# Multiplying constants into an unused bank between dependent steps of a two-network transformer kernel

## The edit

A function `busy` multiplies two constant tiles (the identity as weights, the first 256 columns of the constants as moving data) into a bank whose earlier content has been read, some number of times. Nothing reads the products. It is called before each of the 284 steps of the heads, once, into `m.acc[0]`; 11 times after the mean over the output of each mixer and each feed-forward network of the first network; 6 times before the second network's first product; and 6 times before its feed-forward network. The latter three go into `m.sb[1]`.

```diff
+    def busy(bank, free, times):
+        if free is not None:
+            e.wait_ge(*c.at(*free))
+        for _ in range(times):
+            e.matmul(bank[:, 0:2 * P], m.ident, m.CO[:, 0:2 * P], start=True, stop=True)
+    def busy_at_scores(times):
+        busy(m.sb[1], ("sb_free", *state["sb"][1]) if state["sb"][1] else None, times)
...
         e.matmul(m.misc[:, :], m.const("mean", P), m.tmp[1], start=False, stop=True).then_inc(*c.up("mean_done", ("om", r)))
+        busy_at_scores(11)
...
     for k in range(KT):
         mean_of_x(4, k)
+    busy_at_scores(6)
     three_chunks(*(chunk(("z", z), m.HH, m.HL, ready=h_ready("mix2")) for z in range(3)))
...
     for what, *which in MIXER_ORDER:
+        busy(m.acc[0], ("acc_free", *state["acc"][0]), 1)
         mixer(what, *which)
...
     e.matmul(m.misc[:, :], m.const("mean", P), m.SQA, start=True, stop=True).then_inc(*c.up("mean_done", ("om", 4)))
+    busy_at_scores(6)
     three_chunks(*(chunk(name, m.HH, m.HL, ready=h_ready("ffn2")) for name in (("gate2", 0), ("val2", 0), ("gate2", 1))))
```

## The program it belongs to

```python
for l in range(2):                                   # first network
    h = rms_norm(x, g_pre_mix[l]); z = h @ w_in[l]
    y_attn = band_attention(q, k, v, sink) @ w_attn_proj[l]
    y_conv = (cb * short_conv(cc * cx, conv_w[l])) @ w_conv_proj[l]
    mix = (sigmoid(ga) * y_attn + sigmoid(gb) * y_conv) @ w_out[l]
    x = x + rms_norm(mix, g_post_mix[l])
    h = rms_norm(x, g_pre_ffn[l])
    f = (silu(h @ w_gate[l]) * (h @ w_up[l])) @ w_down[l]
    x = x + rms_norm(f, g_post_ffn[l])
h = rmsnorm(x, norm_mix_g) * (1 + sc_a) + sh_a       # second network
# four heads each of: difference of two softmaxes, forgetting attention,
# stick-breaking attention, sparse attention (compressed, selected, window)
mixed = concat([o_a, o_b, o_c, o_d]) @ w_out
x = x + gt_a * mixed
h = rmsnorm(x, norm_ffn_g) * (1 + sc_m) + sh_m
x = x + gt_m * conv_ffn(h, w_up, conv_w, conv_b, w_down)
```

## Where the time went without the edit

| what | before |
|---|---|
| median of 3 runs | 2867.72 us |
| profiled execution, its own time | 2859.98 us |
| profiled execution, span | 2858.1 us |
| mean granted TensorE clock | 0.947 |
| TensorE busy | 2642.4 us, 92% of the span |
| TensorE weight loads | 2013.8 us, 70% |
| VectorE busy | 1432.3 us, 50% |
| ScalarE busy | 930.5 us, 33% |
| GpSimd busy | 164.7 us, 6% |
| TensorE's share of the chain that ended last | 77% |

### Profiler output for the unedited kernel

One profiled execution on the slowest core, in us unless ns is written; L12 is line 12 of the kernel. 1 busy time (PEld: TensorE's weight loads), 2 busy tenths in 40 slices (PEclk: granted clock), 3 DMA queues, 4 the chain that ended last, 5 costly groups with the idle time before them and its releaser, 6 DMA issues.

```text
span 2858.1 us, 29493 instructions
## 1 busy us (share of the span) xinstructions
PE 2642.4 (92%) x11163; PEld 2013.8 (70%) x11163; DVE 1432.3 (50%) x2654; ACT 930.5 (33%) x1585; POOL 164.7 (6%) x112
## 2 busy tenths in 40 slices
PE   8999999988899999999998889989977677899999
PEld 6666788667688666678866668866764444688887
DVE  5666455555533566655555554353334646455532
ACT  3344322322222324432332223234333334333321
POOL 0000000111110000000011111000000000100000
PEclk9999999999999999999999999999967777999999
DMA  4212333233333221223323333323210000123332
GB/s 141 67 60 63 102 119 116 67 118 114 114 104 103 74 74 60 65 85 118 117 74 111 111 111 111 103 74 126 81 52 1 0 1 0 60 96 96 99 112 92
DMA packets 67211, 242.17 MB, mean 85 GB/s; under 512 B 7510, under 2 KB 7766, under 8 KB 67072
## 3 DMA queue, kind: packets, MB, share of 16 engines
q1 hardware_dynamic: 65088, 234.44, 25.3%
q0 software_dynamic: 832, 3.75, 0.4%
q10 hardware_dynamic: 1152, 2.10, 0.2%
HBM read 238.12 MB, written 2.13 MB: 84 GB/s over the span
## 4 chain that ended last, share of the span: by engine, by line
PE 77%; DVE 9%; ACT 5%; DMA 4%; issue 3%; POOL 1%; POOLq 0%; DVEq 0%; SPq 0%; ACTq 0%
PE bank L394 22%; PE bank L396 21%; PE bank L395 21%; DMA WR<-in_weights 4%; DVE MP L1335 3%; ACT WH L791 2%; PE bank L493 2%; PE bank L516 2%; PE bank L719 1%; POOL CV L1927 1%; PE bank L505 1%; PE bank L411 1%; PE bank L690 1%; PE bank L481 1%; PE bank L676 1%
## 5 line engine op out<-in xcount | busy, mean ns | idle before, releaser
L394 PE MATMUL bank<-HH,WH 128*128 128x512 f32 x2088 | 878.3, 421 | 34.2 <-DVE HL L1263 24.6
L396 PE MATMUL bank<-HH,WL 128*128 128x512 f32 x2088 | 828.5, 397 | 0.0
L395 PE MATMUL bank<-HL,WH 128*128 128x512 f32 x2088 | 827.1, 396 | 0.0
L1237 DVE TENSOR_TENSOR WL<-WR,WH 128x1024 fp32r<-128x1024 f32 x393 | 489.1, 1245 | 566.7 <-ACT WH L791 566.5
L791 ACT ACTIVATE WH<-WR 128x1024 fp32r<-128x1024 f32 x393 | 414.3, 1055 | 825.4 <-PE bank L396 487.5
L394 PEld LDWEIGHTS bank<-HH,WH 128*128 128x128 f32 x2088 | 401.0, 192 | 167.6 <-issue 89.3
L395 PEld LDWEIGHTS bank<-HL,WH 128*128 128x128 f32 x2088 | 401.3, 192 | 93.5 <-issue 18.1
L396 PEld LDWEIGHTS bank<-HH,WL 128*128 128x128 f32 x2088 | 399.4, 191 | 87.3
L396 PE MATMUL bank<-FH,WL 128*128 128x512 f32 x528 | 205.4, 389 | 0.0
L394 PE MATMUL bank<-FH,WH 128*128 128x512 f32 x528 | 205.4, 389 | 0.0
L395 PE MATMUL bank<-FL,WH 128*128 128x512 f32 x528 | 205.4, 389 | 0.0
(11 more groups left out here) (295 smaller groups left out, 2900.3 us busy)
## 6 DMA issues: line engine op xcount, KB each, us to landing
WR<-in_weights SPq DMA_DIRECT2D x441, 512.0 KB, 3.6
xT<-in_x SPq DMA_DIRECT2D x8, 256.0 KB, 7.0
out_x<-xT ACTq DMA_DIRECT2D x8, 256.0 KB, 3.8
WINN<-bias_vectors POOLq DMA_DIRECT2D x1, 1824.0 KB, 8.1
WIND<-bias_vectors POOLq DMA_DIRECT2D x1, 1024.0 KB, 10.6
AUX<-in_aux SPq DMA_DIRECT2D x1, 768.0 KB, 9.1
AUX<-in_aux POOLq DMA_DIRECT2D x1, 384.5 KB, 4.0
WIND<-bias_vectors POOLq DMA_DIRECT2D x1, 256.0 KB, 10.8
```

The source lines that it names most:

```text
L394: e.matmul(bank, hi, hi_x[:, k0 + k, :], start=first and k == 0, stop=False)
L395: e.matmul(bank, hi, lo_x[:, k0 + k, :], start=False, stop=False)
L396: mm = e.matmul(bank, lo, hi_x[:, k0 + k, :], start=False, stop=last and k == nk - 1)
L1237: e.tensor_tensor(m.WL[:, r, :, :], m.WR[:, r, :, :], m.WH[:, s, :, :].bitcast(F32), ALU.subtract).then_inc(*c.up("split_lo", ("lo", n)))
```

## Expected

TensorE's low clock and idle time in the second block's heads were taken as the room: 2867.72 us less 3 in the heads (47 on the path, 50 from the clock) and 12 at six places gives about 2853, range 2818 to 2893.

## Measured

Change in run time: +0.84%.

The changed kernel takes 2886.3 us, the median of five runs (2883.8 to 2895.59). The kernel before ran five times in the same comparison (2855.41 to 2870.85, median 2867.72 us). The changed kernel is slower by the ratio 1.0084 of the two means, with a 95% interval of 1.0054 to 1.0114. The profiled execution has a span of 2882.0 us, 23.9 us more than before, at a mean granted clock of 0.97 in place of 0.947: the clock rose and the time rose with it.

What follows compares the result with a forecast made beforehand.

Steps and rivals of the forecast that it cites:

- The step that failed: Second block's heads: of 122 us of fillers, 75 us fall into 87 us idle and 47 us lie on the path.
- waits for VectorE: Second block's heads: TensorE's idle time is waits for VectorE, up to 8.0 us at a head's start, 2.1 us inside.
- The size of the fillers: Heads: a filler of 256 columns takes 0.43 us near full clock; 284 steps make 122 us of fillers.
- The clock: Heads: mean clock 0.74 over 223 us busy; a full clock could win about 58 us, fillers win back 50.
- The places where networks meet: Six places where networks meet: fillers fit into the gap and win back 2 us each, 12 us in all.
- The loss of 5.4 us of full-clock time at the first place: Stretch around the first place where networks meet: 6.73 us idle, clock 0.91, so about 5.4 us lost.
- The rival that was named: Heads: long starting waits lower the clock, fillers cost up to 0.86 us, heads grow 45 us, about 2900 us; slower 0.25.

## Review

### Why the prediction was wrong

**The main cause.** About 2853 us were forecast, and the kernel took 2886.3 us, slower by the ratio 1.0084, because most of the 284 fillers between the heads' steps stood ahead of steps that were ready. In the kernel before TensorE waited at only 45 of these steps. The fillers hold 99.6 us of the chain of waits over the heads, while the rest of that chain became only 60.8 us shorter (304.5 to 243.7) through the higher clock and the filled waits: 99.6 - 60.8 = 38.8 us, by which the heads grew. With these fillers left out, and those where networks meet kept, the kernel took 2847.28 us, faster than before by the ratio 0.9941. With 128, 256 and 384 columns in each filler the ratios were 1.0029, 1.0084 and 1.0185, while the heads' mean clock rose over 0.85 and 0.92 to 0.97. With 63 fillers kept only where TensorE had waited, the ratio was 0.9904.

The Trainium skill's page "TensorE: Matmul & The Clock Gate", section "Step-by-step: what each phase is for", says that matmuls stay in program order and that only weight loads are pulled ahead. By that rule a filler holds up the step behind it; the trace agrees, with 0.43 us between a filler's start and that of the next step in the last head, where the clock was full with and without fillers and the time from its first score to the end of the heads went from 12.6 to 17.6 us.

**The step that failed** is the share of the fillers that was to fall into idle time. The prediction expected 122 us of fillers in the heads, put 75 us of them into 87 us of idle time and 47 us on the path, and set 50 us from the clock against them, for a net of -3 us. Idle time fell by 45.4 us only, from 82.0 to 36.7, and the heads grew by 38.8 us. Of the 42 us between the two, this term makes 30; the fillers' own time was 17 us longer than forecast, and the clock gave back 5 us more.

The reason given was that some five of a head's thirteen steps lie behind its last score, where TensorE waits anyway. But the waits for a head's first scores fell merely from 41.6 to 33.8 us; it was the other waits of the heads that fell, from 48.1 to 9.9. At six of the twelve first scores the wait lost 0.43 us or less, no more than the one filler that stands directly ahead of the score. For two kinds of start among them, of a forgetting and of a sparse head, the chain of waits leads back to TensorE: VectorE stages the new head only behind work on products that TensorE makes before. Fillers ahead of these products push the end of the wait back together with its beginning. The start of the second forgetting head shows this in the chain of waits of the changed kernel (start, us, what):

```profile
2166.28 0.43 PE bank L367 x2
2166.71 0.23 PE bank L732 x2
...
2168.37 1.11 PE bank L715 x2
...
2173.41 0.21 DVE ONEH L1727
...
2173.76 0.35 PE bank L696
```

The same start in TensorE's timeline of the kernel before, where L715 is L702 and L696 is L683:

```profile
2181.40 2.04 PE L702 MATMUL bank<-OS,CO 128*128 128x512 f32 x2 [2.14 <-ACT OS L1162]
2187.73 0.55 PE L683 MATMUL bank<-Z,QS 128*128 128x128 f32 x1 [4.28 <-DVE ONEH L1712]
```

The fillers (L367) stand on the way to the products (L732 and L715) from which ScalarE and VectorE make what the next head waits for. From the end of the last of these products to the first score it took 4.3 us in both kernels, so the wait shrank only by the filler between them, from 4.28 to 3.86 us. With four fillers directly ahead of that score, in the kernel that had them only where TensorE had waited, the stretch was again 4.3 us and the wait 2.57 us. An idle engine was taken for free time without following what ends its wait.

The prediction also read the idle time as waits for VectorE, up to 2.1 us inside a head. ScalarE ended 32.2 of the 89.7 us of waits, and the longest wait inside a head was 6.3 us. The sum did not hang on this.

**The size of the fillers** was right at the full clock, 0.43 us. But they held TensorE for 139 us in place of 122 (from the start of each record to that of the next instruction), since part of them ran at the low clock, for which the forecast had no term.

**The clock** did what was forecast. It rose from 0.74 to 0.92 in the heads. TensorE's busy time grew by 84.2 us with 139 us of fillers in it, so its other work became some 55 us shorter; 50 had been forecast.

**The places where networks meet** came out in sum, but not in the parts. The forecast was 2 us at each of six places, 12 us in all; 15 us were found between the two traces, and 15.5 us when these fillers were kept alone. The mechanism is there: eleven fillers took the first gap's 5.10 us of idle time down to 0.35, and the products behind it ran at 0.39 us instead of 0.63. But directly at the places only some 6.5 us were won, 1.0 to 1.6 us at each of the first three, 1.2 us at the fourth and fifth together and 1.2 us at the sixth. The rest came in stretches without fillers, 5.5 us of it between the third place and the fourth. Why these ran faster is open: only one execution of the kernel before was traced, and the heads of the five kernels with fillers at the places began 12.4 to 19.8 us earlier than in it. That the sum fits is therefore partly luck. The loss of 5.4 us of full-clock time at the first place was also put too high: it took the clock's shortfall over all 60 us of a stretch in which TensorE was busy for 53.27 us, which gives 4.8 us.

**The rival that was named** had the right direction by another road. It had the clock pulled down and fillers at up to 0.86 us each, ending near 2900 us. The clock was pulled up, and it was fillers at mostly 0.43 us that cost too much. That 2886.3 us still lies between the forecast's 2818 and 2893 us is owed to the width of that range.

### What to carry to other kernels

Put fillers that keep TensorE's clock up directly ahead of a step that waits for another engine, and keep them together shorter than that wait: here 63 placed so held 1.7 us of the chain of waits over the heads, and 284 placed everywhere 99.6 us (ratios to the kernel before of 0.9904 and 1.0084). Fillers longer than a wait were not tried. Before idle time is counted as room, follow the wait back: if it hangs on TensorE's own earlier steps, a filler ahead of those steps moves the wait and does not fill it. A higher clock in the profile is not a gain by itself: the kernel with the highest clock in the heads, 0.97 with fillers of 384 columns, was the slowest at 2915.2 us.

### What the runs showed of the hardware that was not expected

The heads' length changes from one execution to the next with little but the clock. The same instructions took 304.5 us at a mean clock of 0.74 in the kernel before and 315.2 us at 0.71 in the kernel with fillers only where networks meet; the idle time was the same (82.0 and 81.1 us), and all of the difference was busy time.

A few fillers seem to move the clock noticeably: with 63 of them, at 15 places, the heads ran at 0.79, against 0.74 and 0.71 in the two executions without any and 0.92 with 284. Each figure is from one execution.

A wait that ends a fixed time after a product of TensorE's own shrinks by the fillers behind that product and not by those ahead of it. At the start of the second forgetting head the product ended 4.3 us before the score in three kernels, and the wait was 4.28, 3.86 and 2.57 us with none, one and four fillers of 0.43 us behind it.
